# Conditioning weights asked for by a second engine's DMA queue in an eight-core encoder kernel

**Profiler page.** The page is one execution under the profiler, slowest core; times in us unless marked ns, Lnnn a source line. Parts: engine busy times, 40 slices in busy tenths (PEclk is TensorE's granted clock), DMA queues, the critical chain, the costliest instruction groups (busy, mean ns, idle before and its releaser), DMA issues.

```text
span 652.7 us, 9972 instructions; the slowest of 8 cores (640.7 to 652.7 us)
## 1 busy us (share of the span) xinstructions
PE 516.7 (79%) x4120; PEld 429.5 (66%) x4120; DVE 449.6 (69%) x658; ACT 278.2 (43%) x393; POOL 0.2 (0%) x4
## 2 busy tenths in 40 slices
PE   3127788579796796967997779899999899699863
PEld 1017677577776786766886569899965898466410
DVE  0998899998676887679874426778888897422203
ACT  4177211443432434234340565777786672223301
POOL 0000000000000000000000000000000000000000
PEclk9757797789797798988999789899999899799998
DMA  8999999996419995199954926799999999999991
GB/s 250 337 325 332 332 338 305 301 299 211 149 65 292 339 332 199 66 276 334 342 210 160 319 119 248 254 315 338 345 336 341 341 329 345 344 342 342 321 369 70
DMA packets 33479, 182.97 MB, mean 280 GB/s; under 512 B 4184, under 2 KB 4440, under 8 KB 17818
## 3 DMA queue, kind: packets, MB, share of 16 engines
q1 hardware_dynamic: 33434, 182.33, 83.1%
HBM read 182.05 MB, written 0.26 MB: 279 GB/s over the span
## 4 chain that ended last, share of the span: by engine, by line
PE 48%; DMA 20%; DVE 18%; ACT 7%; issue 5%; SPq 1%; DVEq 0%; ACTq 0%
DMA ada_ring<-adaw 12%; PE ps L1190 11%; PE ps L1191 10%; PE ps L1192 10%; DMA w_raw<-wstream 8%; PE ps L1286 7%; DVE ada_ring L844 5%; PE ps L1161 4%; ACT w_hi L600 4%; DVE w_lo L836 3%; PE ps L1180 2%; DVE w_raw L844 1%; ACT mixed L656 1%; DVE w_lo_more L836 1%; PE ps L1145 1%
## 5 line engine op out<-in xcount | busy, mean ns | idle before, releaser
L844 DVE CUSTOM_DVE_ANT_0 ada_ring<-ada_ring,cond,ada_bias 128x1024 f32<-128x1024 f32 x88 | 110.7, 1282 | 30.0 <-DMA ada_ring<-adaw 29.3
L836 DVE TENSOR_TENSOR w_lo<-w_raw,w_hi 128x2048 fp32r<-128x2048 f32 x44 | 100.4, 2291 | 30.8 <-ACT w_hi L600 30.5
L600 ACT CAST w_hi<-w_raw 128x2048 fp32r<-128x2048 f32 x44 | 83.6, 1909 | 81.9 <-PE ps L1192 56.6
L1190 PE MATMUL ps<-h_hi,w_hi 128*128 128x512 f32 (+1 forms) x192 | 73.5, 383 | 8.6 <-DVE rope_b L896 8.6
L1191 PE MATMUL ps<-h_hi,w_lo 128*128 128x512 f32 (+1 forms) x192 | 71.5, 372 | 0.0
L1192 PE MATMUL ps<-h_lo,w_hi 128*128 128x512 f32 (+1 forms) x192 | 71.3, 371 | 0.0
L1190 PE MATMUL ps<-w_hi,h_hi 128*68 128x256 f32 (+1 forms) x160 | 51.5, 322 | 14.1 <-DVE w_lo L836 11.0
L1161 PE MATMUL ps<-probs_t,h_by_token 128*128 128x136 f32 x256 | 42.8, 316 | 19.7 <-ACT mixed L656 18.5
L656 ACT COPY mixed<-ps 128x272 f32<-128x272 f32 x64 | 38.0, 666 | 38.0 <-PE ps L1161 37.7
L1190 PE MATMUL ps<-w_hi,act_parts 128*66 128x256 f32 x184 | 52.6, 286 | 1.8 <-DVE act_parts L1007 1.8
L1161 PEld LDWEIGHTS ps<-probs_t,h_by_token 128*128 128x128 f32 x256 | 37.3, 211 | 24.8 <-ACT mixed L656 22.7
(11 more groups left out here) (144 smaller groups left out, 946.8 us busy)
## 6 DMA issues: line engine op xcount, KB each, us to landing
w_raw<-wstream SPq DMA_DIRECT2D x77, 1024.0 KB, 12.1
w_raw_more<-wstream SPq DMA_DIRECT2D x45, 1024.0 KB, 13.7
ada_ring<-adaw SPq DMA_DIRECT2D x88, 512.0 KB, 11.4
w_raw<-adaw SPq DMA_DIRECT2D x8, 512.0 KB, 18.7
x_all<-xT SPq DMA_DIRECT2D x4, 512.0 KB, 8.5
cond<-cb SPq DMA_DIRECT2D x1, 512.0 KB, 3.4
x_own<-xown SPq DMA_DIRECT2D x1, 264.0 KB
cos<-rope SPq DMA_DIRECT2D x1, 256.0 KB
```

The costliest lines, as they stand in the source:

```text
L600: nc.scalar.copy(hi(n, ALL), raw(n, ALL)).then_inc(hi_ready, 1)
L836: nc.vector.tensor_tensor(lo(n, ALL), raw(n, ALL), hi(n, ALL).bitcast(F32), ALU.subtract).then_inc(lo_ready, 1)
L844: nc.vector.tensor_tensor_reduce(ada(c), ada(c), cond[:, :], 1.0, bias[:, m:m + 1], ALU.mult, ALU.add, modv[:, m:m + 1]).then_inc(mod_read ...
L1190: nc.tensor.matmul(out_, a_hi, b_hi, start=first, stop=False)
```

**Timings so far.**

| what | value |
|---|---|
| time, median of 3 runs | 656.08 us (655.69 to 657.14) |
| profiled execution, its own time | 654.46 us |
| its span on the slowest core (7) | 652.7 us |
| TensorE busy | 516.7 us, 79% of the span |
| VectorE busy | 449.6 us, 69% |
| GpSimd busy | 0.2 us |
| share of the 16 DMA engines | 83.1%, 182.33 MB, mean 280 GB/s |
| SP's wait for a chunk's buffer (line 556) | 189.7 us in 63 times, longest 9.9 |
| SP's wait for a slab's buffer, released by TensorE's line 1192 (line 550) | 190.4 us in 57 times, longest 14.3 |
| SP's wait for the attention to release a slab's buffer (line 550, TensorE's line 1184) | 42.9 us in 3 times, longest 36.7 |

**Reference program.**

```python
def reference(x, c, attn_w_qkv, attn_w_o, conv_w_in, conv_w, conv_w_out, ada_w, ada_b,
              norm_mix_g, norm_ffn_g, ffn_w_in, ffn_w_out, final_g):
    pos = jnp.arange(x.shape[1], dtype=jnp.int32)
    cond = jax.nn.silu(c)
    for i in range(DEPTH):
        mod = (cond @ ada_w[i] + ada_b[i])[:, None, :]
        sh1, sc1, g1, sh2, sc2, g2 = jnp.split(mod, 6, axis=-1)
        h = modulate(rms_norm(x, norm_mix_g[i]), sh1, sc1)
        j = i // N_MIXERS
        if i % N_MIXERS == 0:
            y = dilated_mixture_mixer(h, attn_w_qkv[j], attn_w_o[j], pos)
        else:
            y = short_conv_mixer(h, conv_w_in[j], conv_w[j], conv_w_out[j])
        x = x + g1 * y
        h = modulate(rms_norm(x, norm_ffn_g[i]), sh2, sc2)
        x = x + g2 * swiglu_ffn(h, ffn_w_in[i], ffn_w_out[i])
    return rms_norm(x, final_g)
```

**Patch.** GpSimd, idle before, asks for the 80 chunks behind the head, in order, each when its buffer is free, with semaphores of their own; it starts when 10 chunks of the head are reduced. SP asks for the slabs without the chunks in between. The order of VectorE's work is the same.

```diff
+        chunk_in = [sem(f"chunk_in{i}") for i in range(ARING)]
...
+        def chunk_use(c):
+            return (c - HEAD_CHUNKS) // ARING + 1
...
-            c = 0
             for n in range(2, SLABS):
                 load_slab(n)
-
-                while c < len(CHUNK_SLOT) and tile_slab(CHUNK_SLOT[c]) <= n - CHUNK_LAG:
-                    load_chunk(HEAD_CHUNKS + c)
-                    c += 1
...
+        @block.gpsimd
+        def _(pool):
+            pool.wait_ge(mod_ready, HEAD_CHUNKS - ARING)
+            for c in range(HEAD_CHUNKS, JOBS * KT):
+                if ADA_BEFORE[c] is not None:
+                    pool.wait_ge(mod_ready, ADA_BEFORE[c] + 1)
+                pool.dma_start(ada(c), adaw[CHUNKS[c]]).then_inc(chunk_in[ADA_SLOT[c]], 16)
...
-                dve.wait_ge(ada_in[ADA_SLOT[c]], 16 * ADA_USE[c])
+                if c < HEAD_CHUNKS:
+                    dve.wait_ge(ada_in[ADA_SLOT[c]], 16 * ADA_USE[c])
+                else:
+                    dve.wait_ge(chunk_in[ADA_SLOT[c]], 16 * chunk_use(c))
```

**Estimate beforehand.** No single engine was taken to bound 46 to 350 us; slab and chunk waits, 25.3 + 14.3, capped the gain at some 40 us. Two thirds of two chain waits, 12 to 13 us, counted: 656 - 12 gives 644 us, range 630 to 659.

**Outcome.** The edit cost 1.7% of the run time.

In its measurement the kernel after took 666.86 us (666.38 to 667.84, 4 runs) against 656.61 us for the kernel before, run beside it (656.08 us on record; one of its four runs took 669.11 us): a ratio of 1.0171, 95% interval 1.0141 to 1.0201, so 1.7% slower. What must be known of the clock to read that number: in each of the five executions of after that are listed with their clocks, two or more of the eight cores were granted a mean TensorE clock of 0.81 to 0.85, where all cores of the profiled execution of before had 0.90 to 0.92. The kernel's time is that of its slowest core, and so of such a core.

What follows compares the result with a forecast made beforehand.

Steps and rivals of the forecast that it cites:

- the sum: Whole kernel: about two thirds of two slab waits in the quarters, 12 to 13 us, come off 656 us, giving 644 us.
- nothing for the rest: Waits between 46 and 350 us beyond the two slab waits of 9.99 and 9.27 us were credited with no gain.
- no single engine is the limit: Four quarters, 46 to 350 us: DMA full and VectorE nearly so early; later VectorE, TensorE and load bursts alternate.
- a stage that ends earlier: From 460 us, DMA and TensorE nearly full, work untouched: earlier quarters bring the end forward by about as much.
- The rival that was named: 46 to 90 us: two queues split 333 GB/s, slabs come some 9 us later, 665 us; slower by over 0.2% had 0.19.
- SP's stop at a chunk's buffer holds slabs up: Quarters, 46 to 350 us: slabs stand behind SP's stop, which the change removes; ScalarE waited 25.3 us in five waits.
- the two slab pieces of 9.99 and 9.27 us: Chain of waits in the quarters: SP asks for a slab only after VectorE's chunk reduction; landings take 9.99 and 9.27 us.
- VectorE's wait for chunks shrinks too: 46 to 350 us: VectorE's 14.3 us in ten waits shrinks, since GpSimd asks for chunks while a slab holds up SP.
- the two chain pieces: Two slab landings of 9.99 and 9.27 us in the chain of waits; about two thirds, 12 to 13 us, counted as gain.
- the danger: 46 to 90 us, DMA share 1.00: 6 chunks running ahead, 3 MB, delay slabs TensorE waits for by some 9 us.

**Why the prediction was wrong.**

Predicted were 644 us, 630 to 659, and faster with a chance of 0.68; measured were 666.86 us, 1.7% slower.

**The main cause of the measured outcome is the clock that TensorE was granted, not the new order of the loads.** In each of the five executions of its measurement that are listed with clocks two or more cores were at a mean of 0.81 to 0.85, and the slowest core was such a one; within one execution cores at 0.91 were through after 637 to 638 us and cores at 0.83 to 0.84 after 661 to 665 us. The same kernel, run again in two further measurements, took 642.94 us against 649.77 us (ratio 0.9896, 0.9875 to 0.9917) with no core of either kernel under 0.89, and 648.61 against 657.65 us (medians of the runs without a core under 0.88). With zeros in place of the slabs' weights and x, which leaves every load and wait as it was, it took 643.11 us against 649.84 us for the kernel before with zeros. At the same clock the change is thus faster, by 1.0 to 1.4%. That would put the first measurement at some 647 to 650 us (an estimate: 656.61 us less these shares), so that the lower clock cost it some 17 to 20 us.

**The step that failed** is the sum: it took 12 to 13 us off for waits that go away in the quarters, and counted "nothing for the rest". It thus took for granted that TensorE's own work lasts as long in both kernels. It did not: on the slowest core the same matmul of the attention had a median of 315 ns instead of 279 ns, and the quarters ended later instead of earlier. The table has the start of the first and of the last of these matmuls, which span most of the quarters, and the span, each on the slowest core of its profiled execution (us). The two rows with zeros come from one chip; the row of the kernel run again comes from another chip than the first row:

| kernel | first | last | from first to last | span |
|---|---|---|---|---|
| before | 153.0 | 387.4 | 234.4 | 652.7 |
| after, as first measured | 165.8 | 394.2 | 228.4 | 664.6 |
| after, run again, no core under 0.90 | 163.9 | 377.4 | 213.5 | 641.2 |
| before with zeros | 153.3 | 387.6 | 234.3 | 650.2 |
| after with zeros | 165.2 | 379.0 | 213.8 | 644.0 |

Without the low clock the freed order makes the part between the two some 21 us shorter; with it, 6 us. The kernel after comes to the first of them 11 to 13 us late at either clock, which is the early stretch of which more is said below. Behind the last the low clock costs once more: 270.4 us to the end, against 262.6 to 265.3 us in the other four. So most of the loss to the clock, some 15 us, lies in the quarters, where "no single engine is the limit" was said to hold, and some 5 to 8 us behind them. The other half of the reasoning, that "a stage that ends earlier" brings "the end forward by about as much", roughly held: with zeros the last of these matmuls came 8.6 us earlier and the end 6.2 us earlier. The rival that was named, 665 us through slabs that come later, met the time by accident with another mechanism.

**What the clock answers to is only half settled.** With zeros in TensorE's operands none of 20 executions, in three kernels, had a core under 0.88; with real data it came in 7 of 16 executions of the kernel after (5 of 5, 2 of 6 and 0 of 5 in three measurements), in 6 of 35 of the kernel before that ran beside the experiments (3 of 15, 3 of 11, 0 of 9), and in 3 of 9 of the kernel with the first quarter's chunks asked for by SP (3 of 4, 0 of 5). So it was seen with real data only, which agrees with the Trainium skill, "TensorE: Matmul & The Clock Gate", section "Seeing it yourself", where the limit depends on the data and zeros don't trip it. With the queue moved and the order of before kept, 4 of 4 executions were free of it; beside them 12 of 15 of the kernel before were too, so that this says little. Whether the closer packing of the new order makes it likelier stays open: the counts by kernel point that way, those by chip (0 of 19 on the chip of the last measurement, with three kernels) say that the chip, or its moment, matters at least as much.

**That SP's stop at a chunk's buffer holds slabs up, and that this goes away,** was right. ScalarE's wait for slabs between 46 and 350 us fell from 25.3 us to 3.1 us (2.3 and 9.2 us in two executions with no core under 0.90), and the two slab pieces of 9.99 and 9.27 us left the chain.

**That VectorE's wait for chunks shrinks too** was wrong in sum and right in part: 14.3 us before, 16.3 us after, 15.0 us in an execution with no core under 0.90. Behind 90 us it went from 8.8 us to nothing; between 46 and 90 us it went from 5.5 to 15.0 us. The gain was priced at two thirds of the two chain pieces, 12 to 13 us, and nothing for the rest; but at the same clock the change gave 6.7 to 9.0 us (649.84 - 643.11 and 657.65 - 648.61), a larger gain behind 90 us less a loss before. The stretch from 46 to 90 us, with the DMA engines full, was seen as the danger, but from the wrong side: not the slabs came late, but the chunks. Both queues get nearly the same number of packets there (922 and 904 between 50 and 80 us), SP now runs ahead with its slabs, and the chunks, a third of the bytes, take 21.4 us (median) to land instead of 15.0 us; TensorE waits 14.2 us in one piece behind them. With the first quarter's 20 chunks asked for by SP in the old order, and only the other 60 by GpSimd, that wait is gone and the kernel took 632.66 us against 642.94 us for after on the same chip: the early stretch costs 10.3 us, the order and the second queue together. The full gain of the freed order was about 17 us there (649.77 - 632.66), more than was predicted, and the early stretch gave more than half of it back.

The new queue had a price that the prediction left out: with the chunks asked for by GpSimd in the order of before, the kernel took 661.67 us against 650.29 us (1.0183, 1.0134 to 1.0231) with all cores at 0.88 or more, and VectorE's wait for chunks doubled from 14.3 to 27.4 us. What of it is GpSimd's asking and what the sharing of the engines is not shown. It is no fixed price for each chunk: with 60 chunks on that queue in the freed order the kernel was the fastest of all.

**What to carry to other kernels.**

Before a difference of one or two per cent is put down to a change, lay the granted clock of each core beside its span, for both kernels and for every execution; running both kernels on zeros showed here what the schedules are worth without the clock (643.11 against 649.84 us). A second queue frees the first from its waits, but where the DMA engines are full it also gives up the order in which the two streams came: the one that now runs ahead takes bytes from the one that is needed first, so keep the old order in that stretch and free the queue behind it.

**What the runs showed of the hardware.**

- TensorE was granted a clock between its two levels of 1.2 and 2.4 GHz: on core 2 of the first measurement's profile it was 0.81 in every slice of 8 us from 156 to 220 us, while core 0 of the same die had 1.00 from 156 to 212 us. In another execution all four cores of a die had a mean of 0.77 (684.37 us). The median matmul of 128x136 took 315 ns instead of 279 ns.
- Two queues with work waiting shared the 16 DMA engines by packets and not by bytes: 922 and 904 packets, 6.73 and 3.31 MB in 30 us, and 885 and 920 packets, 6.43 and 3.37 MB in the first measurement's profile. The Trainium skill, "DMA: Bandwidth & Descriptors", section "Queues, rings and completion order", says that each engine goes round its queues packet by packet; the rows agree.
- The same program with the same data differs by chip: the kernel before took 650.3, 659.1 and 649.8 us (medians) on three of them, a spread of 1.4% without any change.
